# Indexer scores of the sample group: four tokens to a partition, two tokens to a turn, eight products at a time

## What was changed

Four consecutive tokens go to one partition: a DMA writes one page into 32 partitions, 1 KB in each, and a tile holds four pages on top of each other. A transpose takes 128 columns, which are two tokens of 64 channels; its result has 128 rows, the upper 64 for one token and the lower 64 for the other. A group is two tiles, that is eight pages (half a sequence), four transposes and one `ixT` of 128 by 512. There are 16 groups. SP loads the even ones and POOL the odd ones, 8 DMAs each, through 12 tile buffers; six groups are issued ahead. Since the order of groups changes the sequence each time, the page numbers are loaded anew for every group. The products run per four groups (a batch): four sequences in the four column quarters, and for each the two row halves into two banks. `zi` is therefore copied once into the lower 64 partitions. The casts and rests of the weights stand between the copies, and the last copies write the scores back in token order. `d_mix <- mix` is issued after SP's third group and waits for phase 2.

```diff
-NIX = 6
+NIX = 12
+NIG = 16
+NIM = 4
-        zi = sb("zi", ID, DB * 32)
+        zi = sb("zi", P, DB * 32)
-        ixT = [ix(f"ixT{i}", ID, 512) for i in range(4)]
+        ixT = [ix(f"ixT{i}", P, 512) for i in range(8)]
+        def index_group(g):
+            return 2 * (g % 4) + g // 4 % 2, g // 8
         def indexer_keys(eng, page, n):
+            b, half = index_group(n // 2)
             if n >= NIX:
-                eng.wait_ge(kb_tr, n - NIX + 1)
-            for q in range(4):
-                r = page(n // 4, 4 * (n % 4) + q)
-                eng.dma_start(ixn[n % NIX][:, q * ID:(q + 1) * ID], cki[bass.ds(r, 1), :, :].rearrange("a p c -> (a p) c")).then_inc(kb_in[n % NIX], 16)
+                eng.wait_ge(kb_tr, (n - NIX) // 2 + 1)
+            for i in range(4):
+                r = page(b, 8 * half + 4 * (n % 2) + i)
+                eng.dma_start(ixn[n % NIX][32 * i:32 * i + 32, :], cki[bass.ds(r, 1), :, :].rearrange("a (p s) c -> (a p) (s c)", s=4)).then_inc(kb_in[n % NIX // 2], 16)
 # SP
-            for n in range(32):
-                if n % 3 != 2:
-                    indexer_keys(sp, page, n)
-                if n == 8:
+            for g in range(0, NIG, 2):
+                indexer_keys(sp, page, 2 * g)
+                indexer_keys(sp, page, 2 * g + 1)
+                if 2 * g + 4 == NIX:
+                    after(sp, 3)
                     sp.dma_start(d_mix, mix[:, :]).then_inc(mx_io, 16)
 # POOL
+            pool.wait_ge(pl_d, 1)
+            pool.dma_start(zi[ID:P, :], zi[0:ID, :]).then_inc(iqh_in, 16)
-            for n in range(2, 32, 3):
-                indexer_keys(pool, page, n)
+            for g in range(1, NIG, 2):
+                indexer_keys(pool, page, 2 * g)
+                indexer_keys(pool, page, 2 * g + 1)
 # PE
-            def ix_mm(n):
-                b, q = n // 4, n % 4
-                evacuated(n)
-                mm(bank[q][32 * (b // 2):32 * (b // 2) + 32, :], zi[:, b * 32:(b + 1) * 32], ixT[n % 4][:, :],
-                   start=(b % 2 == 0), stop=(b % 2 == 1), tile_position=(0, 32 * (b // 2))).then_inc(kb_mm, 1)
+            def ix_mm(batch):
+                half, par = batch // 2, batch % 2
+                evacuated(4 * batch + 2)
+                evacuated(4 * batch + 3)
+                for c in range(4):
+                    b = 2 * c + par
+                    for r in range(2):
+                        rows = slice(64 * r, 64 * r + 64)
+                        last = mm(bank[2 * half + r][32 * c:32 * c + 32, :], zi[rows, b * 32:(b + 1) * 32], ixT[(4 * batch + c) % 8][rows, :],
+                                  start=(par == 0), stop=(par == 1), tile_position=(64 * r, 32 * c))
+                last.then_inc(kb_mm, 1)
+            for g in range(NIG):
+                kturn(g, P)
+                pe.wait_ge(kb_in[g % (NIX // 2)], 128 * (g // (NIX // 2) + 1))
+                for x in range(2):
+                    n = 2 * g + x
+                    for t in range(2):
+                        c0 = 256 * t + 128 * x
+                        last = tr(bank[5 + g % 2][:, c0:c0 + P], ixn[n % NIX][:, t * P:(t + 1) * P], ident)
                 last.then_inc(kb_tr, 1)
+                if g % 4 == 0 and g:
+                    ix_mm(g // 4 - 1)
+            ix_mm(NIM - 1)
 # ACT (DVE likewise, odd groups, with the rests of the weights)
-            for i in range(4):
-                act.copy(quarter(w1hi, i), quarter(w1S, i)).then_inc(w1h_a, 1)
-            for n in range(0, 32, 2):
+            for g in range(0, NIG, 2):
+                act.wait_ge(kb_tr, g + 1)
+                if g >= 8:
+                    act.wait_ge(kb_mm, g // 4 - 1)
+                act.copy(ixT[g % 8][:, :], bank[5][:, :]).then_inc(kb_a, 1)
+                if g % 4 == 2:
+                    act.copy(quarter(w1hi, g // 4), quarter(w1S, g // 4)).then_inc(w1h_a, 1)
 # DVE, the last copies
-                    link(V.tensor_copy(wrk[:, 512 * f:512 * f + 512], bank[f][:, :]))
+                    by_key = wrk[:, 0:PAST].rearrange("p (e n k t r) -> p e r t n k", e=2, k=32, t=2, r=2)[:, f // 2, f % 2]
+                    link(V.tensor_copy(by_key, bank[f][:, :].rearrange("p (t n k) -> p t n k", t=2, k=32)))
```

More of the change, by code:

```diff
@@ L457, in build @@
         si_ev = sem("si_ev")
-        kb_in = [sem(f"kb_in{i}") for i in range(NIX)]
+        kb_in = [sem(f"kb_in{i}") for i in range(NIX // 2)]
         kb_tr = sem("kb_tr")
@@ L581, in build @@
                 kloads.append((4, len(sblocks) - 1, (2, "c", b, q)))
[L582 to L585, removed]
         kkneed, kc_ = [], [0] * NKR
@@ L611, in pgroups @@
             return [t[i:i + 4] for i in range(0, len(t), 4)]
-        kb_gt, g_ = {}, 32
+        kb_gt, g_ = {}, NIG
         for step, u in STEPS:
@@ L725, in take_k @@
             if n >= 4:
-                eng.wait_ge(kb_mm, 32 + n - 3)
+                eng.wait_ge(kb_mm, NIM + n - 3)
             copy(kT[n % 4][:, :], bank[5 + gt % 2][:, :]).then_inc(s, 1)
@@ L1349, in evacuated @@
                 pe.wait_ge(kb_d if g % 2 else kb_a, g // 2 + 1)
-            def ix_mm(n):
-                b, q = n // 4, n % 4
-                evacuated(n)
-                mm(bank[q][32 * (b // 2):32 * (b // 2) + 32, :], zi[:, b * 32:(b + 1) * 32], ixT[n % 4][:, :],
-                   start=(b % 2 == 0), stop=(b % 2 == 1), tile_position=(0, 32 * (b // 2))).then_inc(kb_mm, 1)
-            for n in range(32):
-                pe.wait_ge(kb_in[n % NIX], kneed[n])
-                kturn(n, ID)
-                for i in range(4):
-                    last = tr(bank[5 + n % 2][0:ID, i * P:(i + 1) * P], ixn[n % NIX][:, i * ID:(i + 1) * ID], ident)
+            def ix_mm(batch):
+                half, par = batch // 2, batch % 2
+                evacuated(4 * batch + 2)
+                evacuated(4 * batch + 3)
+                if batch == 0:
+                    pe.wait_ge(iqh_in, 32)
+                for c in range(4):
[13 more added lines that the diff above has]
+                        last = tr(bank[5 + g % 2][:, c0:c0 + P], ixn[n % NIX][:, t * P:(t + 1) * P], ident)
                 last.then_inc(kb_tr, 1)
-                if n >= 1:
-                    ix_mm(n - 1)
-            ix_mm(31)
+                if g % 4 == 0 and g:
+                    ix_mm(g // 4 - 1)
+            ix_mm(NIM - 1)
             mm(bank[4][:, 0:TS], qfi[:, :], kiN[0:ID, :], start=True, stop=True).then_inc(si_ps, 1)
@@ L1439, in _ @@
             after(pe, 5)
-            gt = 32
+            gt = NIG
             def kb(n):
@@ L1776, in _ @@
             act.wait_ge(w1a_in, 16)
-            for i in range(4):
-                act.copy(quarter(w1hi, i), quarter(w1S, i)).then_inc(w1h_a, 1)
-            for n in range(0, 32, 2):
[L1780 to L1784, removed]
+            for g in range(0, NIG, 2):
[5 more added lines that the diff above has]
+                    act.copy(quarter(w1hi, g // 4), quarter(w1S, g // 4)).then_inc(w1h_a, 1)
+            act.wait_ge(kb_mm, NIM)
             act.wait_ge(si_ps, 1)
@@ L1943, in spread_queries @@
                 for par in range(2):
-                    V.tensor_copy(v3(zi, "p (c e r) -> p c e r", e=2, r=32)[:, :, par, 16 * par:16 * par + 16], v3(qfi, "p (c e r) -> p c e r", e=2, r=16)[:, :, par, :])
+                    V.tensor_copy(v3(zi, "p (c e r) -> p c e r", e=2, r=32)[0:ID, :, par, 16 * par:16 * par + 16], v3(qfi, "p (c e r) -> p c e r", e=2, r=16)[:, :, par, :])
                     V.tensor_copy(zq[:, 512:768].rearrange("p (c e r) -> p c e r", e=2, r=32)[:, :, par, 16 * par:16 * par + 16], v3(qf, "p (c e r) -> p c e r", e=2, r=16)[:, :, par, :])
@@ L2210, in rest_of_weights @@
                 V.tensor_tensor(quarter(w1lo, i), quarter(w1S, i), quarter(w1hi, i).bitcast(F32), ALU.subtract).then_inc(w1l_d, 1)
[L2212 to L2218, removed]
+            for g in range(1, NIG, 2):
+                v.wait_ge(kb_tr, g + 1)
+                if g >= 8:
+                    v.wait_ge(kb_mm, g // 4 - 1)
+                V.tensor_copy(ixT[g % 8][:, :], bank[6][:, :]).then_inc(kb_d, 1)
+                if g % 4 == 3:
+                    rest_of_weights(0, g // 4)
             for f in range(5):
```

## What the kernel has to compute

```python
def dsa_core(q, qi, wi, q_pos, k, v, kidx, rel_c):
    dots = jax.nn.relu(jnp.einsum('bthd,bsd->bths', qi, kidx))   # 4 heads, 64 channels
    score = jnp.einsum('bth,bths->bts', wi, dots)
    score = jnp.where((rel >= 0)[None], score, -jnp.inf)
    top_v, top_i = lax.top_k(score, n_keep)                      # 256 keys kept
    ...
ci_all = jnp.concatenate([gather_pages(cache_ci), P['c_kidx']], axis=1)
```

## Baseline

| | |
|---|---|
| median of 3 runs | 2346.68 us |
| lowest, highest of them | 2344.83, 2357.27 us |
| profiled execution, from first to last instruction (span) | 2353.0 us |
| PE busy in it | 2062.9 us, 88% |
| DVE, ACT, POOL busy | 993.2, 543.7, 197.5 us |
| index keys are turned and multiplied in | 1163.9 to 1261.1 us of the span |

### Its profile

One profiled execution on the slowest core, in us unless ns is written; L12 is line 12 of the kernel. 1 busy time (PEld: TensorE's weight loads), 2 busy tenths in 40 slices (PEclk: granted clock), 3 DMA queues, 4 the chain that ended last, 5 costly groups with the idle time before them and its releaser, 6 DMA issues.

```text
span 2353.0 us, 34503 instructions
## 1 busy us (share of the span) xinstructions
PE 2062.9 (88%) x13663; PEld 1663.8 (71%) x13663; DVE 993.2 (42%) x1840; ACT 543.7 (23%) x1005; POOL 197.5 (8%) x360
## 2 busy tenths in 40 slices
PE   5558989999999999799797999989995978878997
PEld 2326867789999999477422999979994333347997
DVE  0020023445553576377713566666551233214332
ACT  2200001132221221144402344452320211113110
POOL 1100000010000000100020000000002004360000
PEclk8666999999999999879955999989997989978999
DMA  8995251113333342910122222332214566664431
GB/s 266 330 329 164 79 227 52 61 60 84 82 81 86 109 114 78 330 39 1 62 66 84 63 68 69 98 100 72 73 37 111 177 209 224 209 186 128 151 124 39
DMA packets 296626, 289.48 MB, mean 123 GB/s; under 512 B 35081, under 2 KB 282361, under 8 KB 295044
## 3 DMA queue, kind: packets, MB, share of 16 engines
q1 hardware_dynamic: 278178, 229.21, 32.0%
q0 software_dynamic: 18288, 58.07, 7.4%
HBM read 269.58 MB, written 30.44 MB: 128 GB/s over the span
## 4 chain that ended last, share of the span: by engine, by line
PE 79%; DMA 10%; DVE 5%; issue 2%; SPq 2%; ACT 2%; POOL 0%; POOLq 0%; DVEq 0%; ACTq 0%
PE bank L1226 10%; DMA wbuf<-in_w_ada_dram 6%; PE bank L1422 6%; PE bank L1211 6%; PE bank L1213 5%; PE bank L1212 5%; PE bank L1423 5%; PE bank L1424 5%; PE bank L1463 4%; PE bank L1597 3%; PE bank L1599 3%; PE bank L1598 3%; PE bank L1354 2%; PE bank L1384 2%; PE bank L1450 2%; DMA wbuf<-in_w_in_dram 2%
## 5 line engine op out<-in xcount | busy, mean ns | idle before, releaser
L1422 PE MATMUL bank<-xtl,w1hi 128*128 128x256 f32 x1024 | 309.9, 303 | 42.4 <-DVE xtl L2243 33.2
L1211 PE MATMUL bank<-h_lo,hw_hi 128*128 128x272 f32 x1024 | 299.8, 293 | 0.9 <-DVE h_lo L2008 0.9
L1423 PE MATMUL bank<-xth,w1lo 128*128 128x256 f32 x1024 | 297.4, 290 | 0.0
L1424 PE MATMUL bank<-xth,w1hi 128*128 128x256 f32 x1024 | 296.7, 290 | 0.0
L1213 PE MATMUL bank<-h_hi,hw_hi 128*128 128x272 f32 x1024 | 296.3, 289 | 0.0
L1212 PE MATMUL bank<-h_hi,hw_lo 128*128 128x272 f32 x1024 | 294.8, 288 | 0.0
L1226 PE MATMUL bank<-wbuf,hT 128*128 128x256 f32 (+3 forms) x1280 | 281.9, 382 | 9.7 <-DMA wbuf<-in_w_in_dram 9.7
L1226 PEld LDWEIGHTS bank<-wbuf,hT 128*128 128x128 f32 (+1 forms) x1280 | 222.6, 189 | 65.5 <-issue 21.5
L1422 PEld LDWEIGHTS bank<-xtl,w1hi 128*128 128x128 f32 x1024 | 201.2, 196 | 46.8 <-DVE xtl L2243 36.9
L2243 DVE TENSOR_TENSOR xtl<-bank,xth 128x512 fp32r<-128x512 f32 x128 | 137.1, 1074 | 185.8 <-ACT xth L1817 184.2
L1817 ACT CAST xth<-bank 128x512 fp32r<-128x512 f32 x128 | 137.0, 1075 | 315.0 <-PE bank L1384 315.0
(11 more groups left out here) (382 smaller groups left out, 3012.0 us busy)
## 6 DMA issues: line engine op xcount, KB each, us to landing
wbuf<-in_w_ada_dram SPq DMA_DIRECT2D x24, 2048.0 KB, 10.0
hw_raw<-in_w_in_dram SPq DMA_DIRECT2D x64, 512.0 KB, 3.9
xnat<-in_cache_a_kv_dram SPq DMA_DIRECT2D x256, 128.0 KB, 2.2
wbuf<-in_w_in_dram SPq DMA_DIRECT2D x8, 2048.0 KB, 9.0
vr<-in_cache_a_kv_dram POOLq DMA_DIRECT2D x128, 128.0 KB, 3.7
kn<-in_cache_a_kv_dram SPq DMA_DIRECT2D x128, 128.0 KB, 2.3
wo<-in_w_out_dram SPq DMA_DIRECT2D x8, 2048.0 KB, 10.9
mix<-mixed SPq DMA_DIRECT2D x2, 4352.0 KB, 18.1
```

The lines of the kernel that those rows point to most:

```text
L1211: mm(o, wh, hl[:, k, tc], start=(k == 0), stop=False)
L1422: mm(o, w1hi[:, cols], xl, start=(s == 0), stop=False)
L1423: mm(o, w1lo[:, cols], xh, start=False, stop=False)
L1424: last = mm(o, w1hi[:, cols], xh, start=False, stop=(s == 31))
```

## Timing with the edit

Faster: a run takes 2.5% less time than it did.

The changed kernel takes 2285.76 us, the median of 5 runs (2282.54 to 2296.05), where the kernel before takes 2346.68 (2344.83 to 2357.27, 5 runs beside it). The ratio is 0.9745, with a 95% interval of 0.971 to 0.9779: faster by 61 us. Forecast were 2290 us and a range of 2283 to 2300.

What follows compares the result with a forecast made beforehand. PE bounded phase 3; afterwards POOL's key issuing would, ending it at 1203.6 instead of 1261.1 us: 57.5 gained, less 1.0 for score copies, 56.5, so 2346.7 becomes 2290 us. Range 2284 to 2297; with the first rival 2283 to 2300.

Steps and rivals of the forecast that it cites:

- PE is the bound, and its load falls below that of the queues: Phase 3 index keys: PE, busy 88.9 of 90 us before, would need only 22.6 us at the low clock.
- A batch is two steps: Phase 3 products: 16 instructions run eight at once, two steps, 1.71 us a batch.
- POOL's chain sets the end: Phase 3 key loading: POOL, slower than SP, issues its last group by 1198.0, landed 1200.0; phase ends at 1203.6.
- page loads under the store: POOL's page-number loads for groups 7 and 9 while mix is stored: 3.46 and 2.0 us.
- SP's first page load: Page numbers SP loads in phase 3 before its first late group, behind the store of mix: 3.0 us.
- Keys on SP behind the store are turned at about 1177: Group 6, queued on SP behind the store of mix, lands at about 1176.5; PE waits from 1170.
- that stall: SP's queue standing still behind the store: group 6 issued from 1176, group 14 landed 1203.1, end 4 us later.
- Casts cost nothing now: ACT's casts and DVE's rests in phase 3, which held PE 6.75 us, now fall in its wait for keys.
- Score copies cost 1.0 us: End of phase 3: DVE writes scores in 16-byte steps, bounds 0 and 1.5 us, 1.0 taken.
- Rival 1, chaining: Products keep strict program order: 9 steps, 7.7 us a batch; gain 48, 2298 us; chance 0.12.
- Rival 2, no packing: Products never run side by side: 16 steps, 13.7 us a batch; gain 30, 2316 us; chance 0.06.
- Rival 3, dearer issues: Key DMAs in the new shape cost more on POOL's 40 issues; at 2.2 us each 2354 us; chance 0.02.

Runs made afterwards that it cites:

- x2: Changed kernel with products alternating between the two row halves only, all in one column quarter; a single run of 2281.5 us.
- x3: Changed kernel with products spread over the four column quarters only, all in row half 0; a single run of 2281.89 us.
- x12: Changed kernel with POOL issuing ten DMAs instead of eight for each of its last five groups, same bytes; stage 45.75 us against 40.9, single run 2284.22 us.
- x8: Changed kernel with 16 tile buffers instead of 12 and eight groups loaded in phase 2 instead of six, store still early; 2277.16 us, ratio 0.9723.
- x4: Changed kernel with all four casts and rests of the weights put back ahead of the copies; 2286.87 us, ratio 0.9771.
- x7: Kernel before, with only the casts and rests of the weights moved between the copies of the keys; 2336.38 us, ratio 0.9974.
- x10: Changed kernel with the last score copies written plainly in bank order, not put back in token order; single run 2279.34 us.
- x9: x8 with the store of mix moved behind SP's last keys; 2280.79 us, ratio 0.9746.
- x1: Changed kernel with all 64 product instructions in one place of the array, so none run side by side; 2303.4 us, ratio 0.9832.
- x11: x8 with the store of mix issued behind the last group's transposes; 2273.87 us, ratio 0.9703.
- x5: Changed kernel with the store of mix moved behind SP's last keys; 2296.22 us, ratio 0.9797.

## Looking back

### Why the prediction was right, step by step

- *PE is the bound, and its load falls below that of the queues.* Right. 16 groups of transposes and four batches leave PE waiting for keys; the wait behind the store alone is 11.84 us.
- *A batch is two steps.* Right: 1.96 us at 0.50, charged 1.71; the term left out what the last instruction takes beyond its step (a single product took 1.91 too). x2 and x3 show that both halvings count. What the prediction cites from the Trainium skill: with the list of eight independent tiles of 64x32 the 1.96 us agree; the rule of program order, taken as strictly as in the first rival, would have given 7.7, and the trace disagrees.
- *POOL's chain sets the end.* Right, shown by x12 (plus 4.84 us) and x8 (minus 6.4). Issues took 0.496 us at a pace of 0.583, charged 0.59. The term that was mis-sized is the page loads under the store: 3.50 and 3.13 us, charged 3.46 and 2.0. That is 1.2 us, as much as the stage came out longer, 40.9 instead of 39.7; what else differs along the chain is smaller and cancels. SP's first page load was charged 3.0, which stands in no row (rows 10 go up to 2.01); it took 3.01, off the path.
- *Keys on SP behind the store are turned at about 1177.* At 1176.80, but by luck, from two errors that hide one another: counted from the start of the stretch it is 16.9 us, where 13.1 were forecast. The stretch began 4 us earlier, and the store landed 13.2 us after its issue (charged 11.8) while SP's issues under it took 1.06 to 1.39 us each. The forecast named that stall as 4 us that could move the end; it didn't, but little was left: SP's last group was turned at 1195.21 and POOL's at 1196.90, 1.7 us apart where the forecast had its keys landed 4.6 us apart.
- *Casts cost nothing now.* Right: x4, 0.3 us, which is within what repeats differ by. x7 adds that in the kernel before the wait for keys behind the store would have taken the place of the wait for the casts; what the casts cost there by way of the clock isn't shown.
- *Score copies cost 1.0 us.* 1.07 us each, 0.69 in x10, as the bounds had it. The tail grew by 0.6 us in the change, so the term was 0.4 too large at the clock it had; at 0.71 x9 and x10 give 1.1.
- *Rival 1, chaining:* refuted by x3 and by the batches themselves. *Rival 2, no packing:* built as x1; its price was too high, 26 us of stage where 14.7 were measured, because it took the low clock for the whole stretch, and the granted clock rose to 1.00 for the last two batches. *Rival 3, dearer issues:* refuted, 496 and 315 ns instead of 534 and 333.

The stage and the tail gained 55.7 us against 56.5. The span came 2 us below the forecast, where the stage was 1.2 us longer than forecast, the tail 0.4 shorter, the rest 1.1 longer and phase 3 began 4.0 earlier; that it fits so well is luck. That the median came 4 us below the forecast is within what the kernel differs by from run to run (2282.54 to 2296.05); the traced run is the slowest of the five and can't explain it.

### What to carry to other kernels

When packing takes PE off the path, price the next queue before praising the packing: here two or four products side by side did nearly as well as eight (two of them at the higher clock), and DMA issues at 0.58 us each and two page loads set what was gained. Here a large store held up the small loads issued behind it, on its own queue and on the other: put it where nothing waits for what comes behind it (x11), not merely behind the loads of its own queue (x5, x9). And cost a stage from its own rows, begin to end, when earlier phases differ by more from run to run than the change's error.

### What the runs showed that was not expected

- Loads of 32 KB on POOL's queue, issued up to 3.5 us behind a 4352 KB store on SP's queue, land 6.8 to 11.8 us after their issue, those just before the store in 2.0; PE waits 10.8 and 11.6 us for the group (x9, x5). In the change five of SP's own eight issues under the store take 1.06 to 1.39 us instead of 0.32, and POOL's page loads 3.1 to 3.5 instead of 1.05.
- PE busy 40.00 of 40 us with transposes and 64x32 products kept a granted clock of 0.50 in the kernel before; in x1 much the same instructions (transposes with 128 weight columns instead of 64), begun at 0.50 after a wait, had brought 1.00 by 1194, 17 us later; x7 held 1.00 for its first tiles, fell to 0.50 in a wait of 7.6 us for keys, and stayed there for 69 us of work without a gap. What decided between the two levels wasn't separated.
- A DVE copy of 128x512 from a bank takes 1.07 us with steps of 16 bytes in its target and 0.69 plain.
